# Delta level products spread over all four 64x64 quarters of the TensorE array

### What is the reference?

```python
    kb = k * beta[..., None]
    lower = jnp.einsum("nbhtd,nbhsd->nbhts", kb, k) * dec_strict
    rhs = jnp.concatenate([v * beta[..., None], kb * jnp.exp(gc)[..., None]], axis=-1)
    sol = lax.linalg.triangular_solve(
        lower + jnp.eye(CHUNK_A, dtype=lower.dtype), rhs,
        left_side=True, lower=True, unit_diagonal=True)
    u, w = sol[..., :dv], sol[..., dv:]
```

### Which lines change?

The heads of each kind of product fall in two pairs. For one pair the product of each chunk goes to the other half of the partitions ("crossed"), for the other pair it stays ("straight"). The crossed blocks stand in one PSUM bank and the straight ones in the next, and successive matmuls go through the four quarters in turn. Which pair is crossed alternates from level to level, so that the order of the heads in X, V and XT changes (`order_of`, `turned_order`). For level 0 the first two heads of XT have to stand in the other half, so that its last subtraction becomes three operations of 128 columns. Copies now read two banks of 128 columns instead of one of 256. W and Y both use banks 4 and 5, YT uses 6 and 7, and the output product of the batch moves from bank 4 to bank 2. The two products of the last level are as before, in other banks. The number of matmuls, and of copies on ScalarE, is unchanged.

```diff
@@ -68,6 +68,21 @@
 KEY_TILES = (SEQ // 128, (PAST + DSEQ) // 128, (PAST + DSEQ) // 128)
 LEVELS = (1, 2, 4, 8, 16, 32)
 PRODUCTS = len(LEVELS) - 1
+
+
+def crossed(i):
+
+    return (0, 1) if i % 2 == 0 else (0, 2)
+
+
+def order_of(i):
+
+    return crossed(i) + tuple(h for h in range(H) if h not in crossed(i))
+
+
+def turned_order(i):
+
+    return (1, 2, 0, 3) if 0 <= i < PRODUCTS - 1 else (0, 1, 2, 3)
 
 
 class Track:
@@ -280,6 +295,7 @@
         LT, LO, X, XT = [[A(H, 64) for _ in range(2)] for _ in range(4)]
         Mb = [A(H, 64) for _ in range(PRODUCTS)]
         Vm = A(H, 64)
+        XTh = A(H, 64)
         conv_at = A.at
         XF = [A(H, 128) for _ in range(2)]
         vb, kbg, kd, wTn, vn = [A(H, 128) for _ in range(5)]
@@ -918,6 +934,12 @@
                         ins = tr(head_of(0, h), qkvT[:, 8 + h, tokens_of(b)])
                     ins.then_inc(P_.mark(("tokv", b)), 1)
 
+                def quarter(bank, part, slot):
+                    return PS[part, bank, 64 * slot:64 * slot + 64]
+
+                def other(part):
+                    return HI_HALF if part is LO_HALF else LO_HALF
+
                 def delta_W(b, i):
                     by_pool(("m", b, i))
                     if i == 0:
@@ -926,9 +948,13 @@
                             by_act(("v5", b - 1))
                     else:
                         by_act(("x", b, i - 1))
-                    for h in range(H):
-                        for part in (LO_HALF, HI_HALF):
-                            ins = mm(block_of(part, 5, h), Mb[i][part, h, :], X[b % 2][part, h, :], start=True, stop=True)
+                    x_at, v_at = order_of(i - 1) if i else order_of(0), order_of(i)
+                    for n in range(2):
+                        for s in (n, 2 + n):
+                            h = v_at[s]
+                            for part in (LO_HALF, HI_HALF):
+                                out = quarter(4, other(part), n) if s < 2 else quarter(5, part, n)
+                                ins = mm(out, Mb[i][part, h, :], X[b % 2][part, x_at.index(h), :], start=True, stop=True)
                     ins.then_inc(P_.mark(("W", b, i)), 1)
 
                 def delta_Y(b, i):
@@ -939,27 +965,35 @@
                             by_act(("xt", b - 1, PRODUCTS))
                     else:
                         by_act(("xt", b, i - 1))
-                    for h in range(H):
-                        for part in (LO_HALF, HI_HALF):
-                            ins = mm(block_of(part, 6, h), XT[b % 2][part, h, :], Vm[part, h, :], start=True, stop=True)
+                    v_at, t_at, n_at = order_of(i), turned_order(i - 1), turned_order(i)
+
+                    for n in range(2):
+                        for s in (n, 2 + n):
+                            h = v_at[s]
+                            for part in (LO_HALF, HI_HALF):
+                                out = quarter(4, other(part), n) if s < 2 else quarter(5, part, n)
+                                ins = mm(out, XT[b % 2][part, t_at.index(h), :], Vm[part, v_at.index(h), :], start=True, stop=True)
                     ins.then_inc(P_.mark(("Y", b, i)), 1)
-                    for h in range(H):
-                        for part in (LO_HALF, HI_HALF):
-                            ins = mm(block_of(part, 7, h), Vm[part, h, :], XT[b % 2][part, h, :], start=True, stop=True)
+                    for n in range(2):
+                        for s in (n, 2 + n):
+                            h = n_at[s]
+                            for part in (LO_HALF, HI_HALF):
+                                out = quarter(6, other(part), n) if s < 2 else quarter(7, part, n)
+                                ins = mm(out, Vm[part, v_at.index(h), :], XT[b % 2][part, t_at.index(h), :], start=True, stop=True)
                     ins.then_inc(P_.mark(("YT", b, i)), 1)
 
                 def delta_W5(b):
                     first, last = halves(b)
                     by_act(("x", b, PRODUCTS - 1))
                     for h in range(H):
-                        ins = mm(block_of(last, 5, h), LO[b % 2][first, h, :], X[b % 2][first, h, :], start=True, stop=True)
+                        ins = mm(block_of(last, 4, h), LO[b % 2][first, h, :], X[b % 2][first, h, :], start=True, stop=True)
                     ins.then_inc(P_.mark(("W", b, PRODUCTS)), 1)
 
                 def delta_YT5(b):
                     first, last = halves(b)
                     by_act(("v5", b))
                     for h in range(H):
-                        ins = mm(block_of(first, 7, h), Vm[last, h, :], XF[b % 2][last, h, last], start=True, stop=True)
+                        ins = mm(block_of(first, 6, h), Vm[last, h, :], XF[b % 2][last, h, last], start=True, stop=True)
                     ins.then_inc(P_.mark(("YT", b, PRODUCTS)), 1)
 
                 def delta_wt(b):
@@ -994,8 +1028,8 @@
                         by_dve(("o", b - 1))
                     for h in range(H):
                         if g:
-                            mm(head_of(4, h), states[:, g, d, h, :], qd[b % 2][:, h, :], start=True, stop=False)
-                        ins = mm(head_of(4, h), vn[:, h, :], aT[b % 2][:, h, :], start=g == 0, stop=True)
+                            mm(head_of(2, h), states[:, g, d, h, :], qd[b % 2][:, h, :], start=True, stop=False)
+                        ins = mm(head_of(2, h), vn[:, h, :], aT[b % 2][:, h, :], start=g == 0, stop=True)
                     ins.then_inc(P_.mark(("o", b)), 1)
 
                 def delta_s(b):
@@ -1646,25 +1680,26 @@
 
                 def delta_x(b, i):
                     by_pe(("Y", b, i))
-                    copy(flat(X[b % 2]), PS[:, 6, 0:256]).then_inc(A_.mark(("x", b, i)), 1)
+                    copy(X[b % 2].rearrange("p (a q) s -> p a (q s)", a=2), PS[:, 4:6, 0:128]).then_inc(A_.mark(("x", b, i)), 1)
                     by_pe(("YT", b, i))
                     if i < PRODUCTS - 1:
-                        copy(flat(XT[b % 2]), PS[:, 7, 0:256]).then_inc(A_.mark(("xt", b, i)), 1)
+                        copy(XT[b % 2].rearrange("p (a q) s -> p a (q s)", a=2), PS[:, 6:8, 0:128]).then_inc(A_.mark(("xt", b, i)), 1)
                     else:
                         act.wait_ge(done["delta_pool"], at("delta_pool", l, ("zero", b)))
                         for part in (slice(0, 64), slice(64, 128)):
-                            ins = copy(XF[b % 2][part, :, part], PS[part, 7, 0:256].rearrange("p (h s) -> p h s", h=H))
+                            ins = copy(XF[b % 2][part, :, part].rearrange("p (a q) s -> p a q s", a=2),
+                                       PS[part, 6:8, 0:128].rearrange("p a (q s) -> p a q s", q=2))
                         ins.then_inc(A_.mark(("xt", b, i)), 1)
 
                 def delta_last(b):
                     lo, hi = slice(0, 64), slice(64, 128)
                     first, last = (lo, hi) if BATCHES[b][1] == 0 else (hi, lo)
                     by_pe(("W", b, PRODUCTS))
-                    f(Vm[last], PS[last, 5, 0:256].rearrange("p (h s) -> p h s", h=H), ACT.Copy, scale=-1.0)\
+                    f(Vm[last], PS[last, 4, 0:256].rearrange("p (h s) -> p h s", h=H), ACT.Copy, scale=-1.0)\
                         .then_inc(A_.mark(("v5", b)), 1)
                     fill(b, 1)
                     by_pe(("YT", b, PRODUCTS))
-                    copy(XF[b % 2][first, :, last], PS[first, 7, 0:256].rearrange("p (h s) -> p h s", h=H))\
+                    copy(XF[b % 2][first, :, last], PS[first, 6, 0:256].rearrange("p (h s) -> p h s", h=H))\
                         .then_inc(A_.mark(("xt", b, PRODUCTS)), 1)
 
                 def delta_wt(b):
@@ -2083,9 +2118,12 @@
                 def delta_xt0(b):
                     d = BATCHES[b][1]
                     v.wait_ge(done["delta_act"], at("delta_act", l, ("lt", b)))
-                    TT(XT[b % 2], LT[b % 2], over(K(f"lev{1 - d}_1"), 1, H), ALU.mult)
-                    v.drain()
-                    TT(XT[b % 2], over(K("pair"), 1, H), XT[b % 2], ALU.subtract).then_inc(D_.mark(("xt0", b)), 1)
+                    TT(XTh, LT[b % 2], over(K(f"lev{1 - d}_1"), 1, H), ALU.mult)
+                    v.drain()
+                    lo, hi = slice(0, 64), slice(64, 128)
+                    for to, of in ((lo, hi), (hi, lo)):
+                        TT(XT[b % 2][to, 0:2], over(K("pair")[of], 1, 2), XTh[of, 0:2], ALU.subtract)
+                    TT(XT[b % 2][:, 2:4], over(K("pair"), 1, 2), XTh[:, 2:4], ALU.subtract).then_inc(D_.mark(("xt0", b)), 1)
 
                 def delta_qd(b):
                     t, d, g = BATCHES[b]
@@ -2094,7 +2132,8 @@
 
                 def delta_v(b, i):
                     by_pe(("W", b, i))
-                    TT(Vm, over(K("pair"), 1, H), PS[:, 5, 0:256].rearrange("p (h s) -> p h s", h=H), ALU.subtract).then_inc(D_.mark(("v", b, i)), 1)
+                    TT(Vm.rearrange("p (a q) s -> p a q s", a=2), over(over(K("pair"), 1, 2), 1, 2),
```

(5 more changed lines are left out.)

### Where does the old version spend its time?

One profiled execution on the slowest core, in us unless ns is written; L12 is line 12 of the kernel. 1 busy time (PEld: TensorE's weight loads), 2 busy tenths in 40 slices (PEclk: granted clock), 3 DMA queues, 4 the chain that ended last, 5 costly groups with the idle time before them and its releaser, 6 DMA issues.

```text
span 1950.8 us, 27716 instructions
## 1 busy us (share of the span) xinstructions
PE 1778.3 (91%) x11669; PEld 1063.6 (55%) x11669; DVE 706.8 (36%) x1602; ACT 539.5 (28%) x1086; POOL 126.3 (6%) x179
## 2 busy tenths in 40 slices
PE   5989999999899999998889899998999999899886
PEld 3568865455555554443355787645555555544333
DVE  2565421374251132221255553116624411422222
ACT  2444321231350012221145333203215301222113
POOL 2012100001000030000000221000100001000000
PEclk7999999999999989999999899999999999999998
DMA  9224602302213427999961353122151133399991
GB/s 332 100 87 175 228 1 92 87 22 92 92 44 122 180 94 291 426 423 431 367 227 44 131 185 131 49 86 44 27 178 44 67 149 130 139 419 425 429 430 44
DMA packets 96107, 344.53 MB, mean 177 GB/s; under 512 B 21114, under 2 KB 23378, under 8 KB 83568
## 3 DMA queue, kind: packets, MB, share of 16 engines
q1 hardware_dynamic: 93040, 338.37, 45.0%
q0 software_dynamic: 2944, 4.39, 1.0%
HBM read 339.33 MB, written 3.41 MB: 176 GB/s over the span
## 4 chain that ended last, share of the span: by engine, by line
PE 76%; DVE 9%; ACT 7%; issue 3%; DVEq 1%; DMA 1%; SPq 1%; ACTq 1%; PEld 0%; PEldq 0%; POOL 0%
PE PS L707 16%; PE PS L1496 11%; PE PS L1523 6%; PE PS L1386 4%; PE PS L714 4%; PE PS L817 4%; PE PS L690 3%; PE PS L1159 2%; PE PS L1273 2%; PE PS L1357 2%; PE PS L931 2%; PE PS L944 2%; PE PS L755 2%; PE PS L1442 1%; PE PS L948 1%
## 5 line engine op out<-in xcount | busy, mean ns | idle before, releaser
L707 PE MATMUL PS<-hT,ring 128*128 128x384 f32 x1216 | 408.6, 491 | 16.5 <-DVE arena L2400 6.4
L1565 ACT ACTIVATE arena<-PS 128x256 f32<-128x256 f32 (+6 forms) x424 | 183.7, 444 | 541.6 <-PE PS L690 190.1
L707 PEld LDWEIGHTS PS<-hT,ring 128*128 128x128 f32 x1216 | 229.5, 191 | 180.1 <-issue 16.4
L817 PE MATMUL PS<-hT,ring 128*128 128x384 f32 x384 | 131.9, 499 | 3.6 <-ACT hT L1598 3.6
L1496 PE MATMUL PS<-arena 128*48 128x512 f32 x512 | 127.1, 592 | 0.6 <-issue 0.6
L1496 PE MATMUL PS<-ring,arena 128*48 128x512 f32 x512 | 126.9, 592 | 0.0
L1523 PE MATMUL PS<-ring,arena 128*48 128x512 f32 x416 | 99.7, 622 | 14.4 <-issue 14.4
L2552 DVE TENSOR_TENSOR hT<-hT,PS 48x512 f32<-48x512 f32 x32 | 33.9, 1059 | 197.1 <-ACT hT L1899 197.1
L817 PEld LDWEIGHTS PS<-hT,ring 128*128 128x128 f32 x384 | 73.8, 195 | 55.0 <-issue 8.9
L690 PE MATMUL PS<-const,arena 128*128 128x128 f32 (+1 forms) x449 | 72.4, 293 | 18.0 <-DMA arena<-in_x_sample_dram 8.4
L1386 PE MATMUL PS<-arena,ring 128*128 128x384 f32 x256 | 86.1, 491 | 0.0
(11 more groups left out here) (353 smaller groups left out, 2403.3 us busy)
## 6 DMA issues: line engine op xcount, KB each, us to landing
ring<-in_w_in_dram SPq DMA_DIRECT2D x26, 2048.0 KB, 10.1
ring<-in_w_expert_down_dram SPq DMA_DIRECT2D x26, 2048.0 KB, 12.3
ring<-in_ada_w_dram SPq DMA_DIRECT2D x24, 2048.0 KB, 11.7
arena<-in_w_expert_gate_dram SPq DMA_DIRECT2D x16, 2048.0 KB, 11.8
arena<-in_w_expert_up_dram SPq DMA_DIRECT2D x16, 2048.0 KB, 14.3
ring<-in_w_expert_gate_dram SPq DMA_DIRECT2D x16, 2048.0 KB, 12.6
ring<-in_w_expert_up_dram SPq DMA_DIRECT2D x16, 2048.0 KB, 13.2
arena<-in_w_expert_down_dram SPq DMA_DIRECT2D x6, 2048.0 KB, 17.6
```

The lines of the kernel that those rows point to most:

```text
L707: ins = mm(out, w[:, k, 128 * c:128 * c + 128], hT[:, k, :], start=k == 0, stop=k == KT - 1)
L817: ins = mm(PS[:, j % 3, 0:N], w[:, k, 128 * (j % 4):128 * (j % 4) + 128], hT[:, k, :], start=k == 0, stop=k == KT - 1)
L1565: return f(out, in_, ACT.Copy)
```

### How long did it take before?

| | before |
|---|---|
| median of 3 runs | 1952.37 us (1946.44 to 1952.89) |
| span of the profiled execution | 1950.8 us |
| TensorE (PE) busy | 1778.3 us, 91% |
| VectorE (DVE) busy | 706.8 us, 36% |
| ScalarE (ACT) busy | 539.5 us, 28% |
| GpSimd (POOL) busy | 126.3 us, 6% |
| chain that ended last, by engine | PE 76%, DVE 9%, ACT 7%, issue 3% |
| of it at lines 931, 944, 948 | 2%, 2%, 1% |
| 120 to 215 us | PE busy 86.61 of 95.00 us, granted clock 0.95 |
| 1130 to 1225 us | PE busy 91.44 of 95.00 us, granted clock 0.98 |

### What was predicted before the run?

TensorE was taken to set the time outside each layer's first batch. 36 + 3 - 2 - 2 = 35 us saved from 1952.4 us gave 1917 us, range 1907 to 1934.

### Faster or slower?

New time over old: 0.9888, so faster.

The changed kernel takes 1929.35 us (median of four runs, 1926.96 to 1931.23), the kernel before 1949.95 us (median of four). The ratio is 0.9888 with a 95% interval of 0.9872 to 0.9904: faster by 1.1%, some 22 us. Forecast were 1917 us, 35 us less than the 1952.4 us of before, and a range of 1907 to 1934.

The account below looks back on a forecast made before the run.

Parts of the forecast that it names:

- a product on a third quarter: Last product of a batch beside the next W in the old trace: overlap from 153.45 to 153.62 us, costing W nothing.
- estimate of 0.015 to 0.019 us a record: With four quarters in W, Y and YT: 0.24 to 0.30 us a group instead of 0.51.
- Three terms of the sum: Group savings 36 us, first batches 3 us more, losses 2 us to VectorE waits and 2 us to short fillers.
- The groups: Five batches of fifteen groups in two layers, 150 groups, each 0.24 us shorter: 36 us saved.
- The waits of the later batches: Losses where TensorE waits for VectorE at a batch's end, 2 us, and at short fillers, 2 us.
- VectorE's longer start of XT: Three operations instead of one, 0.4 us more, counting only where TensorE waits at a batch's end: 2 us in all.
- fillers that no longer hide a copy: Short fillers on TensorE no longer cover a copy once groups are faster: 2 us lost.
- The first batches: First batch of a layer, where products wait for VectorE in part: 3 us more saved.
- The forecast's opening: Save in a layer's first batch, TensorE sets the time and goes from product to filler to product without a gap.
- The strongest way to the other side: Quarters sharing rows do not overlap, groups keep 0.51 us, VectorE pays twelve times 0.4 us: 1957 us; chance of slower 0.03.

### Why was the prediction right in direction and range and 12 us too low?

**The cause of the gain is that four quarters of the array work at once.** In the TensorE timeline a group of eight 64x64 products went from 0.51 to 0.28 us (Y to YT), from 0.61 to 0.39 (W) and from 0.56 to 0.34 (YT). With the results put back into the half of their operands, and the new banks, the new order of heads and the order of issue kept, the groups took 0.61, 0.51 and 0.57 us and the kernel 1951.97 us, ratio 1.0003 (0.9988 to 1.0019); with the crossing it was 0.9841 (0.9824 to 0.9857) for otherwise the same kernel. The Trainium skill, in "TensorEngine Tiling (Array Packing)", section "Key Properties", says that different tiles can run weight loads and matmuls in parallel, and this case agrees: a record started every 0.016 us on four quarters, every 0.031 on two and every 0.064 on one. The forecast drew this from the trace of before, where a product on a third quarter ran beside W without slowing it. Its estimate of 0.015 to 0.019 us a record was met (0.016).

**The order of issue inside a group hardly matters.** The forecast said nothing of it. With the crossed products issued before the straight ones the kernel still had ratio 0.9903 (0.9887 to 0.992): records of Y started (182.41 us) after records of YT that stand behind them (182.38 us). The Trainium skill states in "TensorE: Matmul & The Clock Gate", Part 3, that matmuls start and end strictly in program order; these starts do not, so that here the measurement decides. The trace of before had shown it already: the next W began at 153.45 us, ahead of the last records of the product issued before it, at 153.50 to 153.62 us.

**Three terms of the sum were mis-sized, all to the same side.** The forecast was 36 us for 150 shorter groups in the five later batches of both layers, 3 us more in the first batches, and 4 us lost to waits (2 for VectorE at a batch's end, 2 for short fillers): 35 us net. The traces give 30.9 us, 1.2 us and 7.4 us: 24.7 us net.

- **The groups, 30.9 instead of 36 us.** A group in the middle of a batch saved 0.22 to 0.23 us, near the forecast's 0.24. The first W of a batch that starts beside the last product of the one before saved less: 0.06 us (0.61 to 0.55) in the second batch, since it had already shared the array with a third quarter. These savings add to some 33 us; the other 2 us were not assigned. TensorE spent 6.8 us at 1.2 GHz in these batches in either trace, so the clock has no part in this.
- **The waits of the later batches, 7.4 instead of 4 us.** The waits for the modulation at the end of the third and the fifth batch grew from 0.61 to 1.57 us and from 1.39 to 2.32 us, 3.8 us in two layers. The forecast had 2 us, since it priced only VectorE's longer start of XT. With that start taken back to one operation each wait became 0.47 us shorter, 1.9 of the 3.8 us. The other half is TensorE coming earlier to a VectorE chain that did not get shorter: with the same single operation the first of these waits is 1.10 us with crossing and 0.61 us without. With XT formed behind the modulation the waits fell by 1.32 us each, which shows that this chain sets them. The last batch has few fillers from a next one; its idle time rose from 0.85 to 1.78 us in both layers, 1.9 us, which is the forecast's 2 us for fillers that no longer hide a copy. The rest, 1.8 us, are stops inside a group of 0.67, 0.58, 0.41 and 0.11 us at the seams of the instruction stream; the forecast had no such term.
- **The first batches, 1.2 instead of 3 us.** They wait for VectorE and ScalarE, which also finish the convolution there, and three of their levels have no other work between W and Y. Their idle time rose by 2.5 and 1.1 us, and from its first W to the next batch's a first batch gained 0.57 and 0.68 us: where another engine sets the pace, a faster product turns in part into a longer wait. The clock mixes in: with 10.2 us at 1.2 GHz in both traces the first layer's first batch took 31.15 us before and 30.58 after; in the second layer it spent 10.2 us at that level before and 13.7 after.

The idle times of the first and the last batch were read from the traces and not tested by a run of their own. The forecast's opening, that outside the first batch TensorE goes without a gap, already left out the waits of 0.61 and 1.39 us in the trace of before, which the faster groups then lengthened.

**The rest.** The sum 35.7 - 11.0 = 24.7 us over all batches fits the two stages (300.8 to 276.1 us) and the profiled spans (24.4 us); the medians differ by 20.6 us, the ratio by some 22, inside the spread of single runs. The distance of 12 us from the forecast flatters it by luck: the forecast started from 1952.37 us, and the kernel before has a median of 1949.95 us with its fourth run, so that the gain is 20.6 to 22 us where 35 were forecast. The time at 1.2 GHz is not the reason for the gain: the clock records show 99.2 us of it before and 92.5 and 99.7 us in two traces of the changed kernel, while the kernel without crossing had less, 85.6 us, and was no faster than before. It does blur differences of a few us: on one chip the mean granted clock was 0.976 for the kernel before, 0.975 for the changed one, and 0.978 with one subtraction and with XT behind the modulation. These two gained 8.4 and 8.2 us on the changed kernel, where the waits explain 1.9 and 5.3 and the clock an estimated 4 (from 1.2 us per 0.001 in ten executions of the kernel without crossing). What made the clock fall less often there stays open.

**The strongest way to the other side,** that quarters which share rows do not overlap, did not occur: groups that used all four took 0.28 us, not 0.51.

### What carries over to other kernels?

Where products of 64x64 blocks come in groups of eight, their results can be laid so that a group uses all four quarters: a group took 0.28 us instead of 0.51 here, and the price was two more VectorE operations per batch. Look first in the old trace for a place where a third quarter already runs beside two: here it was the whole ground of the forecast, and it held. ("Quarter" is one 64x64 part of the 128x128 array, chosen by the half of the partitions that the operands come from and the half that the result goes to.) Then walk every wait that the faster engine will meet, not only those that the edit makes longer: of the 35.7 us by which TensorE's busy time fell, 11 went back into idle time, and moving the forming of XT behind the chain that TensorE waits for took 5.3 us of waits out.

### What did the runs show of the hardware that was not expected?

- The starts of products do not always keep program order: with the crossed products issued first, records of Y started at 182.41 us, after records of YT at 182.38 us that stand behind them in the program.
- Each quarter keeps its own pace. One quarter starts a record every 0.064 us, two every 0.031, four every 0.016 us.
- Dense stretches seem to run out of instructions. TensorE's stops inside a group of 64x64 products, 0.1 to 1.3 us and ended by nothing that the trace names, stood only in the kernels with crossing, at block seams of 256 records, and ended 2.2 to 2.6 us after the start of a 16 KB packet on the instruction queue (a packet takes about 1.0 us; 93 of them carry the program's TensorE stream of some 23,800 records, 256 each). The kernels without crossing, slower by 0.2 us a group, had none in their groups, but both had one in a dense run of small products elsewhere: 0.81 us at 32.1 us in the kernel before, 1.17 us at 32.9 us in the one with all results straight. Such stops came, went and moved with an edit on VectorE, and between two executions of the same kernel. That they are waits for instructions is read from where they stand and was not tested.
